# The prompt's last stage in four passes of two tiles instead of two passes of four, with the sample streams placed later

## The diff under test

The helper gets a list of passes with their own places. Every pass has two tiles, so matmuls of the gates, branches and queries are 256 columns wide instead of 512 (or 128 and 384), and all weights are read once in each of four passes instead of two (query weights in four rounds instead of three). Pass one lies wholly before turn 0, pass two's gates too; pass two's rest lies at turns -1 to 18, passes three and four at 20 to 60 and 62 to 103. The three sample streams begin at 110, 173.5 and 210.5 instead of 76, 160 and 203, with closer steps. The activations lie in DRAM as one array each, and a pass reads its 256 columns.

```diff
-def prompt_tail_streams(nc, a, r, sb, banks, sems, starts, per):
+Pass = namedtuple("Pass", "tile tiles gates gate_step out out_step items item_step")
+def prompt_tail_streams(nc, a, r, sb, banks, sems, passes, per):
...
-    items = [(0, c, 0, 1, starts[1] + per * 0.5 * c) for c in range(2 * HP)]
-    items += [(0, c, 1, NB, starts[2] + per * 0.9 * c) for c in range(2 * HP)]
-    items += [(1, c, 0, NB, starts[3] + per * (1.35 * N + 2 + 2.4 * NB + 3 + 1.0 * c)) for c in range(2 * HP)]
...
-    g_at = lambda z, m: start_of(z) + per * 1.35 * m
-    o_at = lambda z, t: start_of(z) + per * (1.35 * N + 2 + 2.4 * t)
+    C = 2 * HP
+    g_at = lambda z, m: passes[z].gates + per * passes[z].gate_step * m
+    o_at = lambda z, t: passes[z].out + per * passes[z].out_step * t
+    i_at = lambda i: passes[i // C].items + per * passes[i // C].item_step * (i % C)
...
     def sync(sp):
-        for z in range(PASSES):
-            yield start_of(z) - 3 * per
+        for z, (t0, nb, *_) in enumerate(passes):
+            yield g_at(z, 0) - 3 * per
             if z:
                 for sem in scores_stored:
-                    sp.wait_ge(sem, 8 * 2 * FIRST)
-                sp.wait_ge(s.h_stored, 16 * NB)
-                sp.wait_ge(s.xn_stored, 16 * NB)
-            sp.dma_start(xT, a.xT_h[z]).then_inc(s.loaded, 16)
-            sp.dma_start(oT, a.oT_h[z]).then_inc(s.loaded, 16)
+                    sp.wait_ge(sem, 8 * C * z)
+                sp.wait_ge(s.h_stored, 16 * t0)
+                sp.wait_ge(s.xn_stored, 16 * t0)
+            cols = slice(t0 * P, (t0 + nb) * P)
+            sp.dma_start(xT[z], a.xT_all[:, :, cols]).then_inc(s.loaded, 16)
+            sp.dma_start(oT[z], a.oT_all[:, :, cols]).then_inc(s.loaded, 16)
...
-                    mm = pe.matmul(pg[M % 2][:, :], wg[M % RW][:, k, :], xT[:, k, :], start=(k == 0), stop=(k == KD - 1))
+                    mm = pe.matmul(pg[M % 2][:, 0:n_t], wg[M % RW][:, k, :], xT[z][:, k, :], start=(k == 0), stop=(k == KD - 1))
...
-                        mm = pe.matmul(pg[i % 2][:, 0:(t1 - t0) * P], wq[i % 3][:, k, :], x2T[:, k, t0 * P:t1 * P], start=(k == 0), stop=(k == KD - 1))
+                        mm = pe.matmul(pg[i % 2][:, 0:n_t], wq[i % 3][:, k, :], x2T[:, k, 0:n_t], start=(k == 0), stop=(k == KD - 1))
...
-                                                                 (-100 * UNIT, -41 * UNIT, -31 * UNIT, 3 * UNIT), UNIT)
-        latent, latent_done = sample_latent_streams(nc, a, r, table, carved(arena), banks, prefixed("smla_"), 76 * UNIT, 1.2 * UNIT, half_scores[NTP // 2])
-        window, window_done = sample_window_streams(nc, a, r, carved(arena), banks, prefixed("swin_"), 160 * UNIT, 0.6 * UNIT, latent_done)
-        tail, tail_s = sample_tail_streams(nc, a, r, carved(arena), banks, prefixed("tail_"), 203 * UNIT, 0.15 * UNIT, window_done)
+        passes = (Pass(0, 2, -84 * UNIT, 0.675, -65 * UNIT, 2.4, -55 * UNIT, 0.65),
+                  Pass(2, 2, -33 * UNIT, 0.675, -1 * UNIT, 2.4, 7 * UNIT, 0.65),
+                  Pass(4, 2, 20 * UNIT, 0.8, 41 * UNIT, 2.4, 49 * UNIT, 0.7),
+                  Pass(6, 2, 62 * UNIT, 0.8, 83 * UNIT, 2.4, 91 * UNIT, 0.7))
+        latent, latent_done = sample_latent_streams(nc, a, r, table, carved(arena), banks, prefixed("smla_"), 110 * UNIT, 0.88 * UNIT, half_done)
+        window, window_done = sample_window_streams(nc, a, r, carved(arena), banks, prefixed("swin_"), 173.5 * UNIT, 0.5 * UNIT, latent_done)
+        tail, tail_s = sample_tail_streams(nc, a, r, carved(arena), banks, prefixed("tail_"), 210.5 * UNIT, 0.13 * UNIT, window_done)
...
-    a.xT_h = [dram(f"xT_scratch{z}", (P, KD, SEQ // 2)) for z in range(2)]
-    a.oT_h = [dram(f"oT_scratch{z}", (P, 10, SEQ // 2)) for z in range(2)]
+    a.xT_all = dram("xT_scratch", (P, KD, SEQ))
+    a.oT_all = dram("oT_scratch", (P, 10, SEQ))
```

More of the change, by code:

```diff
@@ L1977, in sample_tail_streams @@
     return Streams(sync, scalar, vector, tensor), s
-def prompt_tail_streams(nc, a, r, sb, banks, sems, starts, per):
+Pass = namedtuple("Pass", "tile tiles gates gate_step out out_step items item_step")
+def prompt_tail_streams(nc, a, r, sb, banks, sems, passes, per):
     TB = SEQ // 2
-    NB = TB // P
     N = KD * 3
     RW = 3
-    PASSES = 2
     pg, py = banks[0:2], banks[2:4]
-    first = sb("first", [P, KD + 2 * 4 + 2, TB])
-    xT, oT = first[:, 0:KD, :], first[:, KD:, :]
+    first = sb("first", [P, 2 * KD + 2, TB])
+    flat = first.rearrange("p k n -> p (k n)")
+    tokens = lambda z: passes[z].tiles * P
+    xT = [flat[:, 0:KD * tokens(z)].rearrange("p (k t) -> p k t", k=KD) for z in range(len(passes))]
+    oT = [flat[:, KD * tokens(z):(KD + 10) * tokens(z)].rearrange("p (k t) -> p k t", k=10) for z in range(len(passes))]
     wo_out = first[:, 0:2 * KD, :].rearrange("p (c k) n -> p c k n", c=2)
@@ L2005, in prompt_tail_streams @@
     qT = [late[:, 3 * D + u * TB:3 * D + (u + 1) * TB] for u in range(2)]
-    sc = [late[:, 4 * D + u * TB:4 * D + (u + 1) * TB].rearrange("p (t n) -> p t n", t=NB) for u in range(2)]
+    sc = [late[:, 4 * D + u * TB:4 * D + (u + 1) * TB].rearrange("p (t n) -> p t n", n=NK) for u in range(2)]
     keys, keysT = late[:, 5 * D:5 * D + 2 * P].rearrange("p (c e) -> p c e", c=2), late[:, 5 * D + 2 * P:5 * D + 4 * P].rearrange("p (c n) -> p c n", c=2)
@@ L2029, in store @@
+    step = lambda i: passes[i // C].item_step
+    rows_of = lambda z, t: slice((passes[z].tile + t) * P, (passes[z].tile + t + 1) * P)
     def store(sp, i):
-        z, c, t0, t1, _ = items[i]
+        z = i // C
         sp.wait_ge(s.scores_copied, i + 1)
-        rows = a.scores[z * TB + t0 * P:z * TB + t1 * P, c, :]
-        sp.dma_start(rows.rearrange("(t p) n -> p t n", p=P), sc[i % 2][:, 0:t1 - t0, :]).then_inc(scores_stored[i % 2], 16)
+        rows = a.scores[passes[z].tile * P:(passes[z].tile + passes[z].tiles) * P, i % C, :]
+        sp.dma_start(rows.rearrange("(t p) n -> p t n", p=P), sc[i % 2][:, 0:passes[z].tiles, :]).then_inc(scores_stored[i % 2], 16)
@@ L2045, in sync @@
             for m in range(N):
                 c, b, M = m // 3, m % 3, z * N + m
-                yield g_at(z, m) - 2.5 * per
+                yield g_at(z, m) - 1.8 * passes[z].gate_step * per
                 if M >= RW:
@@ L2052, in sync @@
                 sp.dma_start(part(3 * D + M % RW * TB, kk * P), blocks[c]).then_inc(w_loaded[M % RW], 16)
-            yield g_at(z, N - 1) + 1.3 * per
+            yield g_at(z, N - 1) + passes[z].gate_step * per
             sp.wait_ge(s.product_ready, (z + 1) * N)
@@ L2059, in sync @@
                 sp.dma_start(h[t], a.x[rows_of(z, t), :]).then_inc(x_loaded[t], 16)
-            for t in range(NB):
-                T_ = z * NB + t
-                yield o_at(z, t) + 2.2 * per
+            for t in range(nb):
+                T_ = t0 + t
+                yield o_at(z, t) + 0.92 * passes[z].out_step * per
                 sp.wait_ge(s.h_ready, 2 * T_ + 2)
@@ L2066, in sync @@
                 sp.dma_start(a.xn2[rows_of(z, t), :], xn).then_inc(s.xn_stored, 16)
-                if t + 2 < NB:
+                if t + 2 < nb:
                     sp.wait_ge(s.h_stored, 16 * T_ + 16)
                     sp.dma_start(h[t % 2], a.x[rows_of(z, t + 2), :]).then_inc(x_loaded[t % 2], 16)
-            yield o_at(z, NB - 1) + 2.25 * per
-            sp.wait_ge(s.out_ready, (z + 1) * 2 * NB)
+            yield o_at(z, nb - 1) + 2.25 * per
+            sp.wait_ge(s.out_ready, 2 * (t0 + nb))
             sp.dma_start(keys, a.peer_sub_keys.rearrange("c n e -> n c e")).then_inc(s.keys_loaded, 16)
[L2073 to L2087, removed]
+            free = o_at(z, nb - 1) + 2.25 * per
+            for i in range(z * C, (z + 1) * C):
+                yield max(i_at(i) - 1.9 * step(i) * per, free)
+                if i - z * C >= 3:
+                    sp.wait_ge(s.q_ready, i - 2)
+                sp.dma_start(late[:, i % 3 * D:(i % 3 + 1) * D], a.query_blocks[i % C]).then_inc(wq_loaded[i % 3], 16)
+                if i - z * C >= 4:
+                    store(sp, i - 4)
+            yield i_at((z + 1) * C - 1) + 1.5 * step(z * C) * per
+            for i in range((z + 1) * C - 4, (z + 1) * C):
+                store(sp, i)
     def tensor(pe):
-        for z in range(PASSES):
-            yield start_of(z)
+        for z, (t0, nb, *_) in enumerate(passes):
+            n_t = nb * P
+            yield g_at(z, 0)
             pe.wait_ge(s.loaded, 32 * (z + 1))
@@ L2101, in tensor @@
                     if k == KD // 2:
-                        yield g_at(z, m) + 0.4 * per
-                    mm = pe.matmul(pg[M % 2][:, :], wg[M % RW][:, k, :], xT[:, k, :], start=(k == 0), stop=(k == KD - 1))
-                yield g_at(z, m) + 0.8 * per
+                        yield g_at(z, m) + 0.3 * passes[z].gate_step * per
+                    mm = pe.matmul(pg[M % 2][:, 0:n_t], wg[M % RW][:, k, :], xT[z][:, k, :], start=(k == 0), stop=(k == KD - 1))
```

(109 more changed lines are left out.)

23 lines of the change are left out of this document (9 added, 14 removed).

## The program it belongs to

```python
proj = rmsnorm(x, g_attn) @ w_in             # the last 3 x 1024 columns are the gates
o_mla, o_dil, o_mem = ...                    # three kinds of attention
def mixer_merge(x, gates, o_mla, o_dil, o_mem, w_o_mla, w_o_dil, w_o_mem, w_out):
    merged = gates[:, :, 0] * (o_mla @ w_o_mla) + gates[:, :, 1] * (o_dil @ w_o_dil) + gates[:, :, 2] * (o_mem @ w_o_mem)
    return x + merged @ w_out                # gates are sigmoids
def peer(x, w_pq, sub_keys, u_tab, v_tab):   # on rmsnorm(h, g_ffn), blocks of 128 tokens
    q = (xb @ w_pq).reshape(128, 8, 2, 128)
    s = einsum('thpe,pke->thpk', q, sub_keys)        # 16 scores of 128 keys for a token
    # top 16 of each half, top 16 of their 256 sums: 8 x 16 = 128 experts for a token
    u = u_tab[eidx]                                  # 128 rows of 1024 for each token
    a = gelu(einsum('td,tkd->tk', xb, u)) * gate
    return einsum('tk,tkd->td', a, v_tab[eidx])      # and 128 rows of v_tab
```

## The kernel as it stood

| | us |
|---|---|
| median of 3 runs | 5278.85 |
| lowest, highest | 5259.95, 5286.63 |
| the profiled execution's span | 5261.1 |

### Profiler output for the unedited kernel

How to read it: one execution, slowest core, us unless ns; L and a number is a source line. 1 busy time by engine, 2 the same in 40 slices (tenths; PEclk the granted TensorE clock), 3 DMA queues, 4 the chain that set the end, 5 groups by cost and what they waited for, 6 DMA issues and landing times.

```text
span 5261.1 us, 51934 instructions
## 1 busy us (share of the span) xinstructions
PE 3283.9 (62%) x16372; PEld 1563.2 (30%) x16372; DVE 2496.2 (47%) x5985; ACT 582.7 (11%) x1547; POOL 2113.4 (40%) x2221
## 2 busy tenths in 40 slices
PE   6799656796798797668366665666432363433335
PEld 3355335575345433223122222222100131100000
DVE  2011334545011587655565566555675653556520
ACT  1000122332001000000011211211100010000000
POOL 0000100100000145666655555555565654677766
PEclk8899877998898898889577787877655556655667
DMA  5912533202325599999999999999899999999999
GB/s 197 314 58 73 199 111 112 67 24 57 128 68 172 205 326 326 394 412 411 398 382 369 383 377 355 387 376 375 317 411 378 402 410 417 409 402 409 399 374 365
DMA packets 565967, 1544.92 MB, mean 294 GB/s; under 512 B 71737, under 2 KB 235033, under 8 KB 563338
## 3 DMA queue, kind: packets, MB, share of 16 engines
q0 software_dynamic: 305664, 1110.68, 54.2%
q1 hardware_dynamic: 205114, 329.21, 18.0%
q10 hardware_dynamic: 54960, 102.27, 5.6%
HBM read 1472.92 MB, written 117.67 MB: 302 GB/s over the span
## 4 chain that ended last, share of the span: by engine, by line
PE 19%; DMA 19%; DVE 16%; POOL 10%; issue 6%; SPq 2%; ACT 1%; ACTq 0%; DVEq 0%; POOLq 0%
DMA peer_ub<-in_peer_u,peer_eid 12%; DVE peer_ub L2531 11%; POOL peer_ub L2413 6%; PE peer_acc L2653 5%; POOL peer_vb L2432 4%; PE peer_bank L2103 3%; DMA peer_vb<-in_peer_v,peer_eidT 3%; PE peer_bank L2157 2%; PE peer_bank L1237 2%; PE peer_bank L2131 2%; SPq L1545 1%; PE peer_ptu L1270 1%; DMA peer_arena<-in_cache_dil 1%; DMA peer_arena<-in_w_out 1%; PE peer_psc L1252 1%
## 5 line engine op out<-in xcount | busy, mean ns | idle before, releaser
L2413 POOL DMA_INDIRECT peer_ub<-in_peer_u,peer_eid x1024 | 999.6, 976 | 1391.2 <-DVE peer_act_in L2531 655.3
L2531 DVE CUSTOM_DVE_ANT_0 peer_ub<-peer_ub,peer_xp 128x1024 f32<-128x1024 f32 x1056 | 1225.6, 1216 | 678.1 <-DMA peer_ub<-in_peer_u,peer_eid 635.5
L2653 PE MATMUL peer_acc<-peer_vb,peer_Z 128*32 128x512 f32 x4000 | 789.8, 932 | 942.3 <-DMA peer_vb<-in_peer_v,peer_eidT 937.9
L2432 POOL DMA_INDIRECT peer_vb<-in_peer_v,peer_eidT x1000 | 969.0, 969 | 431.6 <-issue 279.0
L2653 PEld LDWEIGHTS peer_acc<-peer_vb,peer_Z 128*32 128x32 f32 x4000 | 142.1, 147 | 1421.3 <-DMA peer_vb<-in_peer_v,peer_eidT 1062.7
L268 PE MATMUL proj_acc<-w_in,xT 128*128 128x436 f32 x1152 | 426.2, 533 | 42.1 <-DMA w_in<-in_w_in 38.9
L2103 PE MATMUL peer_bank<-peer_arena 128*128 128x512 f32 x768 | 354.3, 616 | 84.5 <-issue 29.2
L1237 PE MATMUL peer_bank<-ident,peer_arena 128*128 128x128 f32 x1024 | 215.5, 318 | 213.8 <-DVE peer_arena L1422 164.8
L268 PEld LDWEIGHTS proj_acc<-w_in,xT 128*128 128x128 f32 x1152 | 220.3, 192 | 247.8 <-issue 242.7
L488 POOL TENSOR_TENSOR lat_ytmp<-lat_y,lat_ytab 128x192 f32<-128x192 f32 x36 | 21.5, 599 | 641.0 <-DMA lat_ytab<-in_rope_dil 638.9
L287 DVE COPY proj_o<-proj_acc 128x436 f32<-128x436 f32 x72 | 44.0, 612 | 425.1 <-PE proj_acc L268 425.1
(11 more groups left out here) (407 smaller groups left out, 3947.3 us busy)
## 6 DMA issues: line engine op xcount, KB each, us to landing
peer_arena<-in_cache_mla ACTq DMA_DIRECT2D x256, 144.0 KB
peer_arena<-in_cache_mla SPq DMA_DIRECT2D x256, 144.0 KB
out<-in_cache_dil ACTq DMA_DIRECT2D x8, 4088.0 KB, 84.8
peer_arena<-in_gate_blocks SPq DMA_DIRECT2D x48, 512.0 KB, 4.3
peer_arena<-in_query_blocks SPq DMA_DIRECT2D x48, 512.0 KB, 4.7
peer_arena<-in_cache_dil SPq DMA_DIRECT2D x144, 128.0 KB, 17.2
peer_ub<-in_peer_u,peer_eid POOLq DMA_INDIRECT x1024
peer_vb<-in_peer_v,peer_eidT POOLq DMA_INDIRECT x1000
```

The costliest lines, as they stand in the source:

```text
L2413: pool.indirect_dma_start(ub[n % RING_U][e][:, :], None, a.peer_u, bass.IndirectOffsetOnAxis(ap=at, axis=0)).then_inc(u_loaded[n % RING_U] ...
L2432: pool.indirect_dma_start(rows[e][:, :], None, a.peer_v, bass.IndirectOffsetOnAxis(ap=eidT[t % 2][:, token:token + 1], axis=0)).then_inc(l ...
L2531: ins = dve.tensor_tensor_reduce(out=ub[n % RING_U][e][:, :], in0=ub[n % RING_U][e][:, :], in1=xp[:, :], scale=1.0, scalar=0.0, op0=ALU.mu ...
L2653: mm = pe.matmul(acc[c][e * NS:(e + 1) * NS, :], Z[:, e, j, :], rows[e][:, c * 512:(c + 1) * 512], start=(j == 0), stop=(j == V_TURNS(t) - 1))
```

## A guess before measuring

The chain of the first pass was taken to bound the kernel until the first expert rows, full DMA transfers from there to the end. -109 + 126 + 12 gave about +29 us: 5308 us, range 5255 to 5350.

## Timing with the edit

| | before | after |
|---|---|---|
| median, us | 5271.21 (4 runs) | 5359.86 (4 runs) |
| lowest, highest | 5259.95, 5286.63 | 5351.99, 5368.17 |
| the profiled execution's span | 5261.1 | 5366.6 |

The account below looks back on a forecast made before the run.

Parts of the forecast that it names:

- Moving and packing changes no bytes: Sample streams, moved back and packed: no bytes change, so no term for them in the sum.
- The re-read weights, +126 us: From the start of the gathers to the end: about 95 MB instead of 46; 49 MB at 390 GB/s are +126 us.
- The start, -109 us: Chain before the first expert rows: gathers start about 109 us earlier, from -118 - 28 + 7 + 30.
- -146: Chain before the first expert rows: two tiles save 118 us on the gates and about 28 on the output product.
- +37: Before the gathers: queries grow about 7 us; pass two's gates and a 2.4 MB load beside the first choice give back 30.
- The strongest way to the other side: Fuller first tile hides some new bytes, gates hide first choice: about 40 us fewer, 5238 us; faster by over 0.5%: 0.20.
- The +12 us for the two more passes' waits: Gathers to end: two more passes' waits for activations and 4 MB w_out, plus tail ending just before last choice: 12 us.

## Looking back

### Why the prediction missed: slower as forecast, but three times as much

The forecast was +29 us (5308, at most 5350); measured were +89 (5359.86 against 5271.21, ratio 1.016, interval 1.0144 to 1.0176). The direction held. The forecast had three terms: the expert gathers start 109 us earlier, the transfers of re-read weights cost 126 us, and the waits of two more passes cost 12, while moving and packing the sample's streams "changes no bytes" and was put at nothing. That the sum had the right sign is in part luck: the first two terms were both far too large (109 against 44 earlier, 126 against 68 for the bytes), and their errors nearly cancelled.

**The main cause of the measured slowdown** has two large parts, which the earlier start does not pay for. Reading the weights for each pair of tiles brings 46 MB more into the gathering part: with 42 MB of weight loads left out of passes three and four, the changed kernel took 5292.1 us instead of 5359.9, 68 less. Moving the sample's streams back and packing them costs 43 us: with the streams' new places and steps alone, in the kernel with two passes, it took 5312.4 us against 5269.7. From turn 112 to the end the changed kernel stays 57 to 63 us behind that kernel. A third part, 37 us in turns 0 to 104, belongs to the four passes but not to their bytes. In the profiled executions the parts add up: the first dot product 44 us earlier, 66 for the bytes in turns 0 to 104, 37 for the passes without them, 8 from there to the end, and 38 behind turn 0 for the moved and packed streams, +105 in all. The medians lie 89 apart.

**"Moving and packing changes no bytes", so nothing: this step failed.** It took for granted that bytes are the price wherever the DMA share is near 1. Leaving out 53 of the 75 MB of cache pages showed that they are not. The kernel before took 5272.1 us without them and 5275.5 with them. The packed one (the kernel before with the streams' new places and steps) took 5315.9 and 5312.4. So the pages' bytes do not set the pace in the latent stretch. What does is the engines' in-order work, as read from the waits: none of them is for a DMA there. Its price can be estimated from the turns; a chunk is one of the latent attention's 64 steps, with 8 cache pages:

| | us of a turn | latent chunks in a turn, by the step |
|---|---|---|
| packed kernel, turns 72 to 104, no chunks | 10.97 | 0 |
| kernel before, turns 80 to 152 | 13.99 | 0.83 |
| packed kernel, turns 112 to 168 | 16.19 | 1.14 |

From the last two a chunk costs 7.3 us (2.20 us for 0.303 chunks) and the rest of a turn 7.9. But a turn without chunks takes 10.97, in the window at 408 GB/s and a DMA share of 1.03, and the longest waits of TensorE's loads and of the dot products are for the gathers (196 and 99 us of 250): there the transfers set the pace. So by this estimate a turn costs the larger of 10.97 and 7.9 + 7.3 times its chunks. A turn offers about 3 us in which the engines' work is hidden behind the transfers, and 64 chunks in 56.3 turns use fewer of these than in 76.8. By this estimate the loss is (16.19 - 10.97) x 56.3 - (13.99 - 10.97) x 76.8 = 294 - 232, or 62 us. That is 12 to 19 us more than was measured, and why is open. With only the latent step changed to 0.88, turns 72 to 168 took 51 us more, and the kernel 50 us (5325.4 against 5275.5). The Trainium skill's page "Perfetto Trace Analysis", section "Optimization Strategy", says that where a kernel has regimes with different busiest engines, interleaving them may gain. The runs here agree from the other side: drawing such regimes apart cost 43 to 50 us.

**The re-read weights, +126 us: the mechanism was right, the size too large.** 46 MB more were moved after turn 0, near the 49 forecast. But leaving 42 MB out gave back 68 us. The price of 2.56 us for each MB, that is 390 GB/s, holds only where transfers bound the turn. In turns 32 to 104 of the changed kernel, taking 30 MB away gave 56 us, 1.9 for each MB, and in turns 0 to 32 taking 12 MB away gave 10 us, 0.8 for each.

**The start, -109 us: sized too large.** Halving the columns did exactly what was forecast. The gate products took 121 us instead of 237, and from `w_out` to the first query it took 49 us instead of 78: together -145 us against -146. What failed is the part behind them. From the first query to the first gather 198.5 us passed instead of 140.7, +58 and not +37: the 16 queries, the new load of activations and 24 gates of pass two now all lie ahead of the end of the first choice. VectorE, which makes that choice in its one fixed order, waited 66 us between 1600 and 1790 us for ScalarE's part of these gates:

```profile
DVE peer_arena L2213 <- ACT peer_arena L2177: 66.3, 18, 21.5
```

From the first gather to the first dot product it took another +24 us, which the forecast had not: TensorE's order has pass two's output product ahead of the transpose that the first tile needs, and it waited for `w_out`. In the profiled execution the gate products also began 19 us later. Much of that is spread between executions: in the profiled executions of five kernels with two passes they began at 1346 to 1359 us, in those of three kernels with four passes at 1355 to 1366. -145 + 58 + 24 + 19 is -44, as measured. The profiled executions lie 105 us apart and the medians 89; if that difference comes from this late start, the start gained about 60 us by the medians, an estimate. Moving that output product three turns later changed the end by 7 us, inside the noise: VectorE then stood at the next tile's scores, and 8 of the 10 us won at the first dot were gone by turn 24.

**The strongest way to the other side** was a first tile that hides the new bytes and a choice hidden wholly behind the gates. The first half came in part: 12 MB taken out of turns 0 to 32 gave back only 0.8 us for each MB, so the first tile did hide part of them, but these turns still became 14 us longer. The second half did not come: the choice waited for the gates and was not hidden behind them.

**The +12 us for the two more passes' waits: too small.** Between the packed kernel with two passes and the changed one, turns 0 to 104 differ by 103 us. Leaving 42 MB out gave 66 of those back, and the bytes in these turns were then the same (425.7 and 426.2 MB). The other 37 us are what four passes cost there beside bytes; how much of it is waits, and how much work in narrower and more instructions, was not separated.

### What to carry to other kernels

Before a stream of work is packed tighter or spread, measure a turn with it, at two densities, and a turn without it. If the turn without it is bound by something else, its slack hides part of the stream in every turn over which it is spread, and packing throws that slack away. A DMA share near 1 is no proof of a bound: take half the bytes away in one run and see whether the time moves. When tiles are halved to start earlier, count the re-read weights, and look at what stands in each engine's order between the first gather and the first use.

### What the runs showed of the hardware that was not expected

The DMA share, which adds up the time that packets took, stayed high when the bytes went: 1.00 at 375 GB/s with all pages, 0.94 at 324 without most of them, in a kernel whose turns 104 to 168 took 874.5 and 874.2 us. The packets that remained took longer. For the gathers of turns 104 to 168 in the packed kernel the packets' time rose from 723 to 789 us of all 16 engines while their bytes stayed at 272 MB. Why they took longer with less beside them was not tested. The Trainium skill's page "Perfetto Trace Analysis", section "Identifying the Most-Contended Engine", says to judge DMA by the share of HBM bandwidth and not by occupancy. The runs here agree: the DMA share was 1.03 where the engines waited for the gathers and 1.00 and 0.94 where most page bytes could go at no gain, while the GB/s were 408 against 375 and 344.

Float32 matmuls of 256 columns ran at 3.45 us for 16, of 512 columns at 6.87 for 16, so a product's time went with its columns down to 256, with the weight loads (199 ns each) beside the matmuls. The granted clock was 0.97 and 0.99 in the two stretches of gate products.
